# Late norms, conditioning loads, compression and output stores of a two-block transformer kernel

**Profile.** One profiled execution on the slowest core, in us unless ns is written; L12 is line 12 of the kernel. 1 busy time (PEld: TensorE's weight loads), 2 busy tenths in 40 slices (PEclk: granted clock), 3 DMA queues, 4 the chain that ended last, 5 costly groups with the idle time before them and its releaser, 6 DMA issues.

```text
span 2659.5 us, 34612 instructions
## 1 busy us (share of the span) xinstructions
PE 2601.9 (98%) x12084; PEld 2168.5 (82%) x12084; DVE 1750.9 (66%) x2106; ACT 1232.9 (46%) x1476; POOL 16.5 (1%) x24
## 2 busy tenths in 40 slices
PE   8999999999999999999999899999799999999998
PEld 7888888888878888888888788888678888888886
DVE  6766667556677777777776666875756555655565
ACT  6444456454454444444444544556544444444343
POOL 0000000000000000000000000000000000000000
PEclk9999999999999999999999999999899999999999
DMA  8865556567887787777777577774557666766664
GB/s 295 277 205 160 166 170 194 175 185 229 272 270 247 256 254 254 253 253 253 253 253 246 169 225 225 219 221 158 182 182 223 213 212 207 221 213 210 210 214 134
DMA packets 281030, 582.37 MB, mean 219 GB/s; under 512 B 17840, under 2 KB 28224, under 8 KB 280272
## 3 DMA queue, kind: packets, MB, share of 16 engines
q1 hardware_dynamic: 279312, 574.38, 68.2%
q0 software_dynamic: 1600, 6.38, 0.8%
HBM read 578.57 MB, written 2.11 MB: 218 GB/s over the span
## 4 chain that ended last, share of the span: by engine, by line
PE 86%; DMA 6%; DVE 5%; ACT 2%; issue 1%; SPq 0%; DVEq 0%; POOL 0%; ACTq 0%
PE acc L1129 79%; PE W L1129 4%; DMA raw<-in_w_in 2%; DVE wlo L1571 2%; ACT whi L541 1%; DMA raw<-in_w_out 1%; PE W L1176 1%; DMA raw<-in_w_ada_t 1%; DMA raw<-in_w_ffn_in 1%; DVE raw L1584 1%; ACT arena L568 0%; PE W L1287 0%; DMA arena<-in_rel_rev 0%; PE acc L1425 0%; DVE arena L2178 0%
## 5 line engine op out<-in xcount | busy, mean ns | idle before, releaser
L1571 DVE TENSOR_TENSOR wlo<-raw,whi 128x1024 fp32r<-128x1024 f32 x888 | 1080.3, 1223 | 773.1 <-ACT whi L541 771.2
L541 ACT ACTIVATE whi<-raw 128x1024 fp32r<-128x1024 f32 x888 | 934.7, 1059 | 1150.4 <-PE acc L1129 961.7
L1129 PE MATMUL acc<-whi,hH 128*128 128x512 f32 x2528 | 690.7, 395 | 5.6 <-ACT whi L541 5.6
L1129 PE MATMUL acc<-wlo,hH 128*128 128x512 f32 x2528 | 676.4, 389 | 3.1 <-DVE wlo L1571 3.1
L1129 PE MATMUL acc<-whi,hL 128*128 128x512 f32 x2528 | 678.1, 390 | 0.0
L1129 PEld LDWEIGHTS acc<-wlo,hH 128*128 128x128 f32 x2528 | 474.5, 188 | 103.2 <-DVE wlo L1571 3.9
L1129 PEld LDWEIGHTS acc<-whi,hL 128*128 128x128 f32 x2528 | 476.1, 188 | 100.8
L1129 PEld LDWEIGHTS acc<-whi,hH 128*128 128x128 f32 x2528 | 470.6, 189 | 100.6 <-issue 4.8
L1129 PE MATMUL acc<-whi,yH 128*128 128x512 f32 x992 | 269.5, 393 | 0.0
L1129 PE MATMUL acc<-wlo,yH 128*128 128x512 f32 x992 | 265.4, 389 | 0.0
L1129 PE MATMUL acc<-whi,yL 128*128 128x512 f32 x992 | 265.3, 389 | 0.0
(11 more groups left out here) (189 smaller groups left out, 944.4 us busy)
## 6 DMA issues: line engine op xcount, KB each, us to landing
raw<-in_w_in SPq DMA_DIRECT2D x264, 512.0 KB, 4.5
raw<-in_w_ada_t SPq DMA_DIRECT2D x192, 512.0 KB, 5.1
raw<-in_w_ffn_in SPq DMA_DIRECT2D x176, 512.0 KB, 4.5
raw<-in_w_up SPq DMA_DIRECT2D x128, 512.0 KB, 4.5
raw<-in_w_down SPq DMA_DIRECT2D x128, 512.0 KB, 4.4
raw<-in_w_ffn_out SPq DMA_DIRECT2D x88, 512.0 KB, 5.0
raw<-in_w_out SPq DMA_DIRECT2D x32, 512.0 KB, 5.3
raw<-in_w_o SPq DMA_DIRECT2D x32, 512.0 KB, 4.2
```

What stands on the lines that cost most here:

```text
L541: act.activation(whi[:, v], raw[:, s], ACT.Copy).then_inc(S("w_hi"), 1)
L1129: return pe.matmul(o, l, r, start=start, stop=stop, skip_group_check=True)
L1571: dve.tensor_tensor(wlo[:, v], raw[:, s], whi[:, v].bitcast(F32), ALU.subtract)\
```

**Old kernel.**

- time, median of 3 runs (lowest, highest): 2662.62 us (2658.57, 2665.58)
- the profiled execution's own time: 2661.32 us
- its span: 2659.5 us
- TensorE (PE) busy: 2601.9 us, 98%
- VectorE (DVE) busy: 1750.9 us, 66%
- ScalarE (ACT) busy: 1232.9 us, 46%
- DMA, mean: 219 GB/s, 582.37 MB
- mean granted TensorE clock: 0.991

**Computes.**

```python
def reference(x, ...):
    x = first_block(x, ...)    # two mixers with gates, w_out, gated feed-forward of width 5632
    return second_block(x, c, ...)

def second_block(...):
    mod = silu(c) @ w_ada + b_ada                 # the conditioning, w_ada is 2048 x 12288
    shift_m, scale_m, gate_m, shift_f, scale_f, gate_f = split(mod, 6)
    h = modulate(rms_norm_2(x, pre_norm_mix), shift_m, scale_m)         # norm 2
    q_n, k_c, v_c, ... = split(h @ w_in)
    o_n = nsa_mixer(...)                          # uses compress()
    o_m = moba_mixer(...)
    o = concatenate([o_n, o_m]) @ w_o
    x = x + gate_m * rms_norm_2(o, post_norm_mix)                       # norm 3
    h = modulate(rms_norm_2(x, pre_norm_ffn), shift_f, scale_f)         # norm 4
    f = square(relu(h @ w_up)) @ w_down
    return x + gate_f * rms_norm_2(f, post_norm_ffn)                    # norm 5

def compress(x, pos, w1, w2):                     # 15 blocks of 32 tokens in 2 groups
    return silu(blocks(x, pos) @ w1) @ w2         # w1 is 4096 x 128
```

**Patch.**

- Conditioning loads: `ADA` takes them out of the phases `out`, `ffn1_first` and `wo` and puts as many into the new phases `level`, `gate_a` and `gate_b` of the first block; in `ffn2_first` they start at the seventh unit.
- Late norms: the last addition is done ahead of the last units' splits. TensorE issues `busy` matmuls whose result nothing reads, then turns groups one and two; groups three and four are turned after the first and second unit of the next matmuls, which wait for the high part of a group first and for its low part after the high products. Two more units are split ahead. ScalarE's table for the root is loaded earlier, and the squares of the fourth norm follow each half of a group.
- The two modulation rows are spread by `transpose` in place of a matmul with the identity.
- Compression: the blocks (60 columns) become the stationary operand and the weights (128 columns) move; four small matmuls turn and add the result.
- The output is stored in 8 pieces in place of 4; at the start, the constants, the rows of `x` and the conditioning vector's product come a few units later.

Hunks that only set phase marks or pass the new arguments are left out.

```diff
@@ -131,10 +131,10 @@
 EIGHTH = range(3, 64, 8)
-ADA = {"q_i": [p for p in HALF if p < 32], "out": [p for p in HALF if p < 32],
-       "ffn1_first": [p for p in HALF if p < 16], "ffn1": THIRD,
-       "qn": [p for p in HALF if p < 16], "moba": [p for p in HALF if p < 48], "wo": [p for p in HALF if p < 16],
-       "ffn2_first": range(1, 16, 4), "ffn2": [p for p in EIGHTH if p < 32]}
+ADA = {"q_i": [p for p in HALF if p < 32], "level": range(2, 96, 4), "gate_a": range(2, 32, 4), "gate_b": range(2, 32, 4),
+       "out": (),
+       "ffn1_first": (), "ffn1": THIRD, "qn": [p for p in HALF if p < 16], "moba": [p for p in HALF if p < 48], "wo": (),
+       "ffn2_first": range(6, 16, 3), "ffn2": [p for p in EIGHTH if p < 32]}
@@ -279,14 +279,15 @@
                for y in (yH, yL)]
-        hidP = W[:, 3, 0:128].rearrange("p (k c) -> p k c", k=2)
+        hidP = W[0:60, 3, 0:256].rearrange("p (k n) -> p k n", k=2)
+        hidS = W[:, 3, 256:316].rearrange("p (k c) -> p k c", k=2)
         hid = arena[:, 3072:3584].rearrange("p (k g c) -> p k g c", k=2, g=2)
...
         hsg = blk(9)[:, 960:1020].rearrange("p (k c) -> p k c", k=2)
-        hsum = blk(9)[:, 1984:2044].rearrange("p (k c) -> p k c", k=2)
+        hidR = blk(9)[0:60, 0:256].rearrange("p (k n) -> p k n", k=2)
         turns = [blk(6)] * 5 + [blk(7)] * 4
@@ -387,10 +388,11 @@
                 load(wv["w_in"][:, u * KU:(u + 1) * KU, DA:DA + GCOL])
-                if u == 3:
+                if u == 6:
                     sp.dma_start(cst[:], A["consts"]).then_inc(S("tables_in"), 16)
-                if u in (4, 5):
-                    sp.dma_start(xn0[:, u - 4], A["x"][(u - 4) * P:(u - 3) * P]).then_inc(S(f"x_rows{u - 4}"), 16)
+                if u in (5, 7):
+                    t = (u - 5) // 2
+                    sp.dma_start(xn0[:, t], A["x"][t * P:(t + 1) * P]).then_inc(S(f"x_rows{t}"), 16)
             group("w_in", DA + GCOL, 3)
@@ -401,18 +403,30 @@
             pl.leave(2, 24, 0, 0, 1)
+            pl.phase("level")
+            with sp.Fori(0, 2) as i:
+                pl.enter(i, 32 + 8, 0, 0, 1)
+                for j in range(4):
+                    for u in range(8):
+                        load(wv["w_in"][:, u * KU:(u + 1) * KU, ds(i * 4 * GCOL + (3 * DA + j * GCOL), GCOL)])
+            pl.leave(2, 32 + 8, 0, 0, 1)
+            pl.phase("gate_a")
+            for j in range(4):
+                group("w_in", 7 * DA + j * GCOL, 8)
             pl.ada = ()
-            looped("w_in", 3 * DA, 12, 8)
             looped("w_proj_a", 0, 4, 4)
-            looped("w_in", 7 * DA + D, 4, 8)
+            pl.phase("gate_b")
+            for j in range(4):
+                group("w_in", 7 * DA + D + j * GCOL, 8)
+            pl.ada = ()
             looped("w_proj_b", 0, 4, 4)
...
             with sp.Fori(0, 2) as i:
-                pl.enter(i, 24, 0, 0, 1)
+                pl.enter(i, 16, 0, 0, 0)
                 for j in range(2):
...
                         load(wv["w_out"][:, u * KU:(u + 1) * KU, ds(i * 2 * GCOL + j * GCOL, GCOL)])
-            pl.leave(2, 24, 0, 0, 1)
+            pl.leave(2, 16, 0, 0, 0)
@@ -482,9 +496,10 @@
             for c in range(4):
-                sp.wait_ge(S("x_done"), c + 1)
-                sp.dma_start(cols(out.rearrange("(t p) n -> p t n", p=P), c), cols(X, c)).then_inc(S("stored"), 16)
-            sp.wait_ge(S("stored"), 64)
+                for t in range(TT):
+                    sp.wait_ge(S("x_done"), 2 * c + t + 1)
+                    sp.dma_start(out[t * P:(t + 1) * P, c * GCOL:(c + 1) * GCOL], cols(X, c)[:, t]).then_inc(S("stored"), 16)
+            sp.wait_ge(S("stored"), 128)
@@ -560,11 +575,13 @@
-            def token_square(k, c, src):
+            def token_square(k, c, src, each=None):
...
                 for t in range(TT):
+                    if each:
+                        act.wait_ge(S(each), 2 * c + t + 1)
                     ins = act.activation(junk[:, c % 2, t], cols(src, c)[:, t], ACT.Square, accum_out=ssq[:, c, t:t + 1])
@@ -581,6 +598,8 @@
                 for c in range(4):
+                    if c >= 2:
+                        hi()
                     ps = odd if c % 2 else turned
@@ -904,11 +925,10 @@
-            for c, ahead in enumerate((0, 2, 2, 0)):
+            root_table()
+            for c, ahead in enumerate((0, 2, 1, 1)):
                 for _ in range(ahead):
                     hi()
-                if c == 3:
-                    root_table()
                 act.wait_ge(S("ff_sum"), 40 + c + 1)
@@ -1042,13 +1062,12 @@
             hi()
+            root_table()
             hi()
-            root_table()
             square_o(3)()
...
             for c in range(4):
-                act.wait_ge(S("x_mix"), c + 1)
-                token_square(4, c, X)
+                token_square(4, c, X, each="x_mix")
             root(4)
@@ -1062,7 +1081,7 @@
                     turned_hi(n, 0, yH)
-                for _ in range(3):
+                for _ in range(3 - max(0, begin - 4)):
                     hi()
@@ -1152,6 +1170,8 @@
                     products(xh, whi, True, False)
+                    if mid:
+                        mid(u)
                     products(xl, whi, False, False)
@@ -1163,10 +1183,10 @@
-            def h_ready(index):
+            def h_ready(index, part):
                 def run(u):
                     if u % 2 == 0:
-                        pe.wait_ge(S("h_lo"), 4 * (index - 1) + u // 2 + 1)
+                        pe.wait_ge(S(part), 4 * (index - 1) + u // 2 + 1)
                 return run
@@ -1184,17 +1204,28 @@
                     w = modA[:, a, n % 2 * 8 + j:n % 2 * 8 + j + 1].to_broadcast([P, P])
-                    ins = mm(turned[:, j * P:(j + 1) * P], w, ident, True, True)
+                    ins = pe.transpose(turned[:, j * P:(j + 1) * P], w, ident)
                 ins.then_inc(S("row_mm"), 1)
+            def busy(n):
...
+                for _ in range(n):
+                    mm(W[:, 2, 0:P], ident, ident, True, True)
...
             def modulated(index, odd):
-                for c in range(4):
-                    pe.wait_ge(S("xn"), 4 * (index - 2) + c + 1)
-                    if c >= 2:
-                        pe.wait_ge(S("h_ready"), 4 * (index - 1) + c - 1)
-                        pe.wait_ge(S("h_part"), 4 * (index - 2) + c - 1)
-                    turn(cols(O, c), odd if c % 2 else turned, "h_turn")
+                def chunk(c):
+                    def run():
+                        pe.wait_ge(S("xn"), 4 * (index - 2) + c + 1)
+                        if c >= 2:
+                            pe.wait_ge(S("h_ready"), 4 * (index - 1) + c - 1)
+                            pe.wait_ge(S("h_part"), 4 * (index - 2) + c - 1)
+                        turn(cols(O, c), odd if c % 2 else turned, "h_turn")
+                    return run
+                busy(14 if index == 2 else 36)
+                chunk(0)()
+                chunk(1)()
+                return {0: chunk(2), 1: chunk(3)}
@@ -1393,7 +1427,8 @@
                 pl.phase("ffn1" if down else "ffn1_first")
-                group(8, hH, hL, free[0:1], ready=None if down else h_ready(1), hooks=hooks)
+                group(8, hH, hL, free[0:1], ready=None if down else h_ready(1, "h_hi"),
+                      mid=None if down else h_ready(1, "h_lo"), hooks=hooks)
                 group(8, hH, hL, free[1:2])
@@ -1427,7 +1462,7 @@
             gg = PHASES["cmp_kv"][1]
-            group(8, hH, hL, (("ff_sum", 43),), ready=h_ready(2))
+            group(8, hH, hL, (("ff_sum", 43),), ready=h_ready(2, "h_hi"), mid=h_ready(2, "h_lo"), hooks=later)
             pl.phase("qn")
@@ -1441,8 +1476,9 @@
                         wh, wl = whi[:, pl.v % NSPLIT, c], wlo[:, pl.v % NSPLIT, c]
-                        mm(hidP[:, kind, 0:60], wh, x.rearrange("p e c -> p (e c)"), u == 0 and k == 0, False)
-                        ins = mm(hidP[:, kind, 0:30], wl, x[:, 0], False, u == 3 and k == 7)
+                        both = x.rearrange("p e c -> p (e c)")
+                        mm(hidP[:, kind], both, wh, u == 0 and k == 0, False)
+                        ins = mm(hidP[:, kind], both, wl, False, u == 3 and k == 7)
                     ins.then_inc(S("w_used"), 1)
@@ -1465,6 +1501,14 @@
                 ins.then_inc(S("gates_turn"), 1)
...
+            def hidden_turn():
...
+                pe.wait_ge(S("hid_rows"), 1)
+                for kind in range(2):
+                    mm(hidS[:, kind], hidR[:, kind], ident[0:60, 0:30], True, False)
+                    ins = mm(hidS[:, kind], hidR[:, kind], ident[0:60, 30:60], False, True)
+                ins.then_inc(S("hid_sum"), 1)
@@ -1650,8 +1695,10 @@
                 h_low(index, h32, 1)
+                lo()
                 evac(2)
                 h_low(index, h32, 2)
+                lo()
                 evac(3)
@@ -1785,16 +1832,19 @@
                 return lambda: [f() for f in fs]
```

(58 more changed lines are left out.)

**Forecast.** TensorE, busy 98% of the span, was taken as the bound; 4 - 1 + 12 + 3.5 + 3 + 1.5 = 23 us gained gave 2639.5 us, range 2628 to 2652 us.

**Outcome.** Run time went down by 1.0%.

The changed kernel takes 2632.63 us (median of 4 runs, 2631.24 to 2634.30). The ratio to the kernel before is 0.9898, 95% interval 0.9882 to 0.9914: 23 to 31 us less. The profiled execution took 2634.3 us. A fourth run of the kernel before took 6497.32 us and is left out of every comparison.

A forecast was written before the change was run, and what follows sets the result against it.

The forecast's parts named there:

- the two late norms: Norms before `w_in` and `w_up`: earlier addition, TensorE kept at work and later turns together give 12 us.
- The last addition: Put ahead of splits, it comes some 2 us earlier before `w_in` and gains 4 to 5 us before `w_up`.
- Turning groups three and four behind units: At both late norms, starting matmuls after two turned groups saves another 2 us per norm.
- Keeping TensorE at work ahead of the first turn: At both late norms, `busy` matmuls shorten the first turn's eight passes from 1.97 us: 1 us back per norm.
- The output projection: `out` and first feed-forward units: transfers limit TensorE there; taking 24 conditioning loads out gives about 4 us back.
- 1 us of new waits: In the stages that receive the moved conditioning loads, at 163 GB/s with VectorE busy 113 of 175 us: 1 us lost.
- Compression: Eight units of 16 matmuls, 1.69 us each: 3 us gained if the smaller stationary operand helps and DMA keeps up.
- The strongest way to end slower: Compression +14 us in place of -3, 32 moved reductions holding TensorE in level and gate stages +32: about 2687 us; slower 0.04.
- Row spreads: Transposes halve a spread's sixteen passes (1.78 us), four times: 3.5 us gained.
- Output pieces and start: Smaller output pieces at the end and the changed start give 1.5 us together.

The follow-up runs named there:

- the six experiments: Six kernels, each the changed one with some part undone: 2637.42, 2636.18, 2633.96, 2634.37, 2642.95 and 2634.97 us.

**Why the prediction was right, and which steps missed.**

The forecast was 2639.5 us with a range of 2628 to 2652 us, 23 us faster; measured were 2632.63 us, 23 to 31 us faster, and 27.0 us between the two traces. The sign and the main mechanism were right: the change takes away waits of TensorE, which was busy for 98% of the span, and in two places needless work. Several sizes missed, to either side, and partly made up for each other: the output projection, the norms and the compression gave 8.3 us more than forecast, the output pieces, the start and a wait that wasn't foreseen 4.4 us less.

**The main cause is the two late norms.** From the last product to the third unit of the next matmuls they took 21.5 and 33.0 us and now take 16.4 and 24.5 us, and the 14 units behind the second run 1.4 us faster, as matmuls behind a wait of 2.15 us there no longer run at the lower clock: 15.0 of the 27.0 us. With the addition put back behind the last split, the turns back before the first unit, the extra matmuls left out and the conditioning loads put back among the last splits, the kernel took 2642.95 us in place of 2632.63, and in its trace these stretches took 14.6 us more, while a wait of 2.2 us near the end, told of below, was absent. The forecast was 12 us, too small. Its parts:

- *The last addition, 2 us and 4 to 5 us.* Right in size: it starts 2.3 and 4.8 us earlier. Put back behind the split alone, it came 2.3 and 2.2 us later, which cost 3.2 and 2.0 us to the third unit. Of the other 2.6 us of the second norm, 1.8 us were three small operations of the modulation and a row's product, which stood between the last split and the addition; the forecast named conditioning work there. The conditioning loads themselves were worth little: with them back among the splits the addition came 3.7 us after the start of the last product, in place of 3.4.
- *Turning groups three and four behind units, 2 us per norm.* Undone alone: 3.1 and 1.7 us.
- *Keeping TensorE at work ahead of the first turn, 1 us per norm.* Leaving the extra matmuls out cost 0.9 and 1.8 us. But the step as told, that the first turn gets shorter, came true only at the first norm, 1.97 to 1.09 us. At the second TensorE still stands idle for 3.5 us after them and the first turn takes 1.97 us; what they help there is the first unit.

These parts can't be added up: undone one by one they make 7.2 us at the first norm, where all together make 6.2 us, since each of them also decides how long TensorE stands idle, and so its granted clock. The stretches of 20 us from the end of the last product of the first norm on had a mean granted clock of 0.74 before and 1.00 after. A turn of eight passes takes about twice the time at the lower of the two levels, 1.2 GHz, as at 2.4 GHz (1.97 us at 0.50 and 1.09 us at 1.00). By the Trainium skill, page "TensorE: Matmul & The Clock Gate", section "What's actually happening", "the default state is throttled, and activity releases the throttle"; the trace agrees, with 1.09 us after 1.3 us of waiting and 1.97 us after 3.5, 4.4 and 11.6 us.

**The output projection: 4 us were forecast, 7.5 us came.** The step that failed is the size of the term: it was read off the busy time of TensorE, 148.7 of 154 us. That leaves 5.3 us, which are four waits, but not what a wait leaves behind: after the longest, of 3.3 us, the granted clock was 0.50 from 796.7 to 800.1 us, and the slow matmuls count as busy. Between the starts of units the four waits gave back 6.1 us and the slow stretch 1.3 us. The count shows the whole: 675 matmuls in that window before and 707 after, and 32 matmuls at a step of 0.227 us make 7.3 us. By the Trainium skill, page "Perfetto Trace Analysis", section "Identifying the Most-Contended Engine", the matmul busy share is not a good measure of how close a kernel is to its bound; this window agrees. With the 24 loads back the kernel took 2637.42 us, and 6.8 of the 7.5 us returned. That the transfers were the limit, and not VectorE's work for the loads, is argued: no run parts the two.

The forecast's 1 us of new waits at the loads' new place did not come true. The profiled execution of the changed kernel lost 1.1 us where VectorE does the heads' norm in the first gate's stage, but five kernels with the same loads there lost none of it (25.2 us for these units, as before, against 26.4 us). So the agreement of 1.1 with 1 is luck, and the cause of that one wait stays open. In the level stage VectorE's work grew from 113 to 128 us in 175 us at no cost.

**Compression: 3 us were forecast, 4.8 us came.** The direction was right, and the term was too small: a unit's 16 matmuls take 0.96 us in place of 1.69, 5.8 us in all, and the four matmuls that turn the result take 1.0 us back. With the blocks' 60 columns stationary a matmul follows the one before after 0.060 us, with 128 columns after 0.111 us, although 128 columns move in place of 60 and 30. The strongest way to end slower had 128 moving columns double that cost; they don't. By the Trainium skill, page "TensorE: Matmul & The Clock Gate", section "LDWEIGHTS (loading the stationary operand)", that load takes a time in proportion to its columns. The trace is near it, 0.060 being 0.54 of 0.111 where 60 is 0.47 of 128. Whether the load or the moving columns set the 0.060 us stays open: 24 stationary and 256 moving columns took 0.115 us, and half as many moving columns could make 0.060 us as well.

**Row spreads: 3.5 us forecast, 3.7 us came.** A transpose takes one pass where the matmul with the identity took two: eight records in 0.9 us in place of sixteen in 1.8.

**Output pieces and start: 1.5 us were forecast, -0.6 us came.** The pieces had the wrong sign. The tail grew by 0.7 us: a piece of 256 KB lands 3.1 us after its issue and one of 512 KB after 2.9 us, so smaller pieces don't land sooner, and there are twice as many. With 4 pieces the tail was 12.1 us again. The start gained 0.1 us in this trace; six more kernels with the same start finish it 2.0 us earlier to 0.6 us later than the kernel before, so its share isn't settled.

One thing was not foreseen: at the branch back of the last loop TensorE waits 2.2 us, and the profile names nothing that it waits for. In the traces of the six experiments this wait is 0 to 1.5 us, and only 0.1 us in the kernel with the loads put back, which runs the same matmuls; the kernel before has none. The records of the instruction queue point to a cause: in the five traces with a shorter wait the next matmul starts 2.6 us after a packet of 16 KB of that queue, and in this trace 4.3 us after two that started together. So TensorE seems to wait for code; no run was made to test it. Without this wait the traces would differ by 29 us.

**What to carry to other kernels.**

Where an engine is busy for 98% of the span, list its waits by place and ask of each what the engine does just before: a last addition queued behind a split that itself waits for that engine is the cheapest time to get. Where transfers seem to be the limit, count the matmuls in a window rather than read the busy time, and move loads that nobody awaits to a stage with room. Before a wait that one trace shows is put down to the change, look for it in the traces of kernels that share that part. Put short dependent steps behind work that is ready, and expect the gains to interact where idle time also lowers the clock.

**What the runs showed of the hardware.**

- The granted clock depends on what TensorE did before: the first turn took 1.09 us at a clock of 1.00 after 1.3 us of waiting, and 1.97 us at 0.50 after 3.5 us. The length of the wait alone doesn't settle it. A wait of 2.15 us at the first relu of the up projection was followed by fast matmuls in the changed kernel (the first four records span 1.17 us, at 1.00), and by slow ones (2.05 us, at 0.50) in the kernel before, in which TensorE had also stood idle longer some 50 us earlier; why it does so there was not tried.
- Matmuls at the lower clock count as busy: behind a wait of 3.3 us they followed each other after 0.43 us in place of 0.227, with no idle time between them in the profile.
- A matmul of the compression with 60 stationary and 128 moving columns follows the one before after 0.060 us, one with 128 stationary and 60 or 30 moving columns after 0.111 us: the moving columns don't set the longer step.
- The first matmul behind a branch back started 2.6 us after a packet of 16 KB of the instruction queue in five traces, whether TensorE had waited 0.1 or 1.5 us.
- A store of 256 KB took 3.1 us to land and one of 512 KB 2.9 us.
